# Index scores of the sparse layer, computed by pairs of heads on different array rows, four items later

### What does this kernel compute?

```python
p = rms_norm(h, norm1_g) @ w_in     # u_pool, q, c_lat, q_idx, k_idx, w_idx, cb, cc, cu, g_raw
s = jnp.einsum('bqhd,bkd->bqhk', q_idx, k_idx)             # 8 heads of 32
score = jnp.einsum('bqhk,bqh->bqk', jax.nn.relu(s), w_idx * INDEX_SCALE)
score = jnp.where(causal, score, -jnp.inf)
_, sel = lax.top_k(score, 128)
logits = jnp.einsum('bqhd,bqkd->bqhk', q, c[sel]) * ATTN_SCALE
out = jnp.einsum('bqhk,bqkd->bqhd', softmax(logits), c[sel])
```

### What was edited?

The eight items that hold index scores begin four items later, at `q` 5 (so the last is `cb` 0), and with them the sixteen items of the top search. Two heads are computed at one place: head 2k and head 2k + 1, which lie on different groups of 32 array rows, write to banks 4 and 5, and to 6 and 7; the pair stands after every fourth slice. The first pair waits in addition for `c_ready`, after which banks 6 and 7 are free. The relus wait for the pair.

```diff
--- before.py
+++ after.py
@@ -1936,7 +1936,7 @@
         last_stats = RowStats(s, h, None, "l_", junk=junk_2)
 
         units = [(t, hd) for t in range(NT) for hd in range(IDX_H)]
-        IDX_FROM, IDX_ITEMS = at["q", 1], 8
+        IDX_FROM, IDX_ITEMS = at["q", 5], 8
         TOP_FROM = IDX_FROM + IDX_ITEMS
         pairs = [(t, hd) for t in range(NT) for hd in range(AH)]
         NP = len(pairs)
@@ -2105,10 +2105,11 @@
 
             def relu(n):
                 t, hd = units[n]
-                act.wait_ge(S["scored_i"], n + 1)
+                act.wait_ge(S["scored_i"], n // 2 + 1)
                 if n >= 2:
                     act.wait_ge(S["summed"], n - 1)
-                pair = bank[:, I_BANK:I_BANK + 2, :].rearrange("p b n -> p (b n)")
+                first = I_BANK + 2 * (hd % 2)
+                pair = bank[:, first:first + 2, :].rearrange("p b n -> p (b n)")
                 act.activation(rel[:, n % 2, 0:seen(t)], pair[:, 0:seen(t)], ACT.Relu).then_inc(S["relued"], 1)
 
             def attend(n):
@@ -2226,18 +2227,21 @@
                 last.then_inc(S["item_done"], 1)
 
             def index_scores(n):
-                t, hd = units[n]
+
                 if n == 0:
                     pe.wait_ge(S["act_taken"], plan.count[at["index", 2]])
-                if n:
+                    pe.wait_ge(S["c_ready"], 1)
+                else:
                     pe.wait_ge(S["relued"], n)
-                r = slice((hd % 4) * IDX_D, (hd % 4 + 1) * IDX_D)
-                lhs = qi[r, hd // 4, t * P:(t + 1) * P]
+                t = units[n][0]
                 w0 = min(seen(t), BANK)
-                last = pe.matmul(bank[:, I_BANK, 0:w0], lhs, ki[r, 0:w0], start=True, stop=True)
-                if seen(t) > BANK:
-                    last = pe.matmul(bank[:, I_BANK + 1, 0:seen(t) - BANK], lhs, ki[r, BANK:seen(t)],
-                                     start=True, stop=True)
+                for part in (slice(0, w0), slice(w0, seen(t))):
+                    if part.start == part.stop:
+                        continue
+                    for hd in (units[n][1], units[n + 1][1]):
+                        r = slice((hd % 4) * IDX_D, (hd % 4 + 1) * IDX_D)
+                        last = pe.matmul(bank[:, I_BANK + 2 * (hd % 2) + part.start // BANK, 0:part.stop - part.start],
+                                         qi[r, hd // 4, t * P:(t + 1) * P], ki[r, part], start=True, stop=True)
                 last.then_inc(S["scored_i"], 1)
 
             def attend(n):
@@ -2290,8 +2294,8 @@
                 units_here, steps_here = list(index_units(i)), list(steps(i))
 
                 def after(kt):
-                    if units_here and kt % 2:
-                        index_scores(units_here[kt // 2])
+                    if units_here and kt % 4 == 3:
+                        index_scores(units_here[2 * (kt // 4)])
                     if steps_here and kt in (2, 5, 7):
                         attend(steps_here[(2, 5, 7).index(kt)])
 
```

### What does the profiler show before the change?

How to read it: one execution, slowest core, us unless ns; L and a number is a source line. 1 busy time by engine, 2 the same in 40 slices (tenths; PEclk the granted TensorE clock), 3 DMA queues, 4 the chain that set the end, 5 groups by cost and what they waited for, 6 DMA issues and landing times. The chain is left out here.

```text
span 2847.4 us, 34827 instructions
## 1 busy us (share of the span) xinstructions
PE 2669.3 (94%) x13237; PEld 2271.9 (80%) x13237; DVE 1479.9 (52%) x3039; ACT 940.9 (33%) x1435; POOL 968.9 (34%) x607
## 2 busy tenths in 40 slices
PE   7988677999999999999999999869998999899998
PEld 6876456888888888889999999856986677688886
DVE  1136433899765222225888888643883444333322
ACT  3115322333344222223333333243234642322222
POOL 3310020048888888504767774000340000000000
PEclk9989568999999999999999999979999999999999
DMA  4200025665557766647999999552332123233321
GB/s 152 76 8 6 1 90 171 205 205 123 147 118 210 166 145 145 150 160 266 375 364 364 362 365 366 185 167 58 83 89 60 38 67 130 70 93 99 92 94 67
DMA packets 335029, 436.52 MB, mean 153 GB/s; under 512 B 58960, under 2 KB 248304, under 8 KB 334352
## 3 DMA queue, kind: packets, MB, share of 16 engines
q1 hardware_dynamic: 275472, 366.97, 39.0%
q0 software_dynamic: 59392, 67.34, 10.3%
HBM read 366.98 MB, written 67.24 MB: 152 GB/s over the span
## 5 line engine op out<-in xcount | busy, mean ns | idle before, releaser
L1614 DVE TENSOR_TENSOR pe_wl<-pe_raw,pe_wh 128x1024 fp32r<-128x1024 f32 x272 | 353.7, 1302 | 459.2 <-ACT pe_wh L1460 459.1
L217 PE MATMUL bank<-pe_xh,pe_wh 128*128 128x512 f32 x1152 | 452.4, 393 | 9.3 <-DVE pe_wl L1614 9.3
L221 PE MATMUL bank<-pe_xh,pe_wl 128*128 128x512 f32 x1152 | 449.1, 390 | 0.0
L220 PE MATMUL bank<-pe_xl,pe_wh 128*128 128x512 f32 x1152 | 449.0, 390 | 0.0
L1399 POOL DMA_INDIRECT scratch_sums<-pe_pick,pe_cell_u x256 | 416.6, 1627 | 78.1 <-issue 77.3
L1460 ACT ACTIVATE pe_wh<-pe_raw 128x1024 fp32r<-128x1024 f32 x272 | 287.6, 1057 | 325.5 <-PE bank L221 320.8
L2333 DVE TENSOR_TENSOR s_wl<-s_raw,s_wh 128x1024 fp32r<-128x1024 f32 x143 | 198.6, 1393 | 308.0 <-ACT s_wh L2075 307.0
L217 PE MATMUL bank<-pe_hh,pe_wh 128*128 128x384 f32 x1024 | 344.6, 337 | 0.0
L221 PE MATMUL bank<-pe_hh,pe_wl 128*128 128x384 f32 x1024 | 344.1, 336 | 0.0
L220 PE MATMUL bank<-pe_hl,pe_wh 128*128 128x384 f32 x1024 | 344.1, 336 | 0.0
L217 PEld LDWEIGHTS bank<-pe_xh,pe_wh 128*128 128x128 f32 x1152 | 216.7, 188 | 53.5 <-issue 9.5
(11 more groups left out here) (443 smaller groups left out, 4722.5 us busy)
## 6 DMA issues: line engine op xcount, KB each, us to landing
pe_raw<-in_peer_u SPq DMA_DIRECT2D x128, 512.0 KB, 4.4
pe_raw<-in_peer_v SPq DMA_DIRECT2D x128, 512.0 KB, 8.0
scratch_hidden<-pe_a_out SPq DMA_DIRECT2D x128, 256.0 KB, 2.2
pe_a_in<-scratch_hidden SPq DMA_DIRECT2D x128, 192.0 KB, 5.9
s_raw<-in_w_in SPq DMA_DIRECT2D x48, 512.0 KB, 3.8
s_raw<-in_w_gate_up SPq DMA_DIRECT2D x44, 512.0 KB, 3.9
scratch_sums<-pp_zeros SPq DMA_DIRECT2D x16, 1024.0 KB, 6.1
pe_added_gate<-scratch_sums SPq DMA_DIRECT2D x32, 512.0 KB, 9.0
```

Of the source, the lines that this page charges most:

```text
L217: first = pe.matmul(out, lhs[0], rhs[0], start=start, stop=False, skip_group_check=skip)
L220: pe.matmul(out, lhs[0], rhs[1], start=False, stop=False, skip_group_check=skip)
L221: return pe.matmul(out, lhs[1], rhs[0], start=False, stop=stop, skip_group_check=skip)
L1614: dve.tensor_tensor(wl[:, i % RING, :], raw[:, i % RAW, :], wh[:, i % RING, :].bitcast(F32), ALU.subtract).then_inc(S["w_lo"], 1)
```

### How fast was the old version?

| what | value |
|---|---|
| time, median of three runs | 2847.56 us |
| the profiled execution: its own time, its span | 2849.3 us, 2847.4 us |
| mean granted TensorE clock | 0.956 |
| busy: PE, DVE, ACT, POOL | 94%, 52%, 33%, 34% |
| the index scores on TensorE, first and last start | 1921.7 us, 1998.1 us |
| PE busy from 1920 to 2120 us, granted clock there | all but 1.15 us, 1.00 |
| that 1.15 us | ahead of an index score at 1933.1 us, ended by a relu of ScalarE |
| rounds of the top search on VectorE | 2003.6 to 2095.1 us |
| convolution on GpSimd (L2058 to L2067) | 2085.6 to 2119.8 us |

### What was predicted before the run?

TensorE was taken to bound the kernel where the change acts. Savings of 5, 4.4, about 1.5 and the 1.15 us gap, together 12 us, less 2 to 3 given back, net -9, gave 2838.5 us, 8 in 10 between 2830 and 2846.

### What happened to the run time?

The kernel needs nearly the same time, 0.27% less.

The changed kernel took 2841.61 us, the median of 20 runs, against 2850.05 us for the kernel before in 20 runs beside it: a ratio of 0.9973, 95% interval 0.9966 to 0.9981, or 7.7 us less (5.4 to 9.7); the two medians themselves lie 8.4 us apart. The forecast set out from 2847.56 us, and here the kernel before itself sat 2.5 us higher. The changed kernel's profiled execution has a span of 2839.8 us against 2847.4 us.

The account below looks back on a forecast made before the run.

Parts of the forecast that it names:

- TensorE bounds this stretch: Where index scores are inserted, TensorE is busy in nearly every slice, products 0.23 us apart; a score costs its inserted price.
- the gap of 1.15 us: TensorE's one idle gap, behind the norm of the latent rows, was to go: 1.15 us.
- the 30 us at which all the scores had been priced: Price of 32 index scores on TensorE: 17.6 us of streaming and 12.8 us fixed, 30 us in all.
- Entering and leaving the small matmuls half as often: Index scores enter and leave small matmuls 16 times, not 32, at about 0.3 us each: 5 us saved.
- hidden weight loads: In the paired index scores on TensorE, hidden weight loads were to give about 1.5 us.
- Overlap of the two heads: One head's second pass runs beside the other's first: three pass times for four, a quarter of 17.6, 4.4 us saved.
- Given back: Search rounds beside GpSimd's convolution slow VectorE's weight splits; 2 to 3 us lost, with one wait in the last index items.
- The way to the other side: Heads do not overlap, leaving 5 us; VectorE late 2.7 us in four or five items, 12 us: 2854 us; slower, 0.10.

### Why was the prediction right in its result and wrong in both of its terms?

The main cause of the measured 7.7 us: the pairs of heads and the move took 16.7 us out of the stage that holds the index scores (from item `q` 0 to item `cb` 3, 102.2 us against 118.9), and two new waits of TensorE for weights, with the slower clock behind each, gave 8.1 us back (4.3 and 3.8). The forecast was 12 us gained and 2 to 3 given back, net 9, at 2838.5 us. That the net came near the 8.6 us that the stages of the two profiles show is luck: the gain was forecast nearly 5 us too small and the loss between 5 and 6 us too small.

- **TensorE bounds this stretch, so a score costs what it inserts between the products.** Held. With only the move made, the stage shrank by 1.0 us, about the gap of 1.15 us; with the pairs on top it shrank by another 15.7, about half of the 30 us at which all the scores had been priced.
- **Entering and leaving the small matmuls half as often, 5 us, and hidden weight loads, 1.5 us.** Held together: with pairs whose heads share their 32 array rows, so that they do not overlap, the stage was 6.0 us shorter than with single scores at the same place, for 6.5 forecast. No run tells the two apart.
- **Overlap of the two heads, three pass times for four, 4.4 us.** Mis-sized: 9.7 us. I had let the second pass of one head run beside the first of the other. The trace shows two of a pair's four matmul records start together (both by 1947.40 us), where with shared rows the second came 0.2 us behind the first, and so two pass times for four. A pair takes 0.44 us to the next product at 144 columns and 1.18 at 528, the same as one head before; on shared rows it took 0.68 and 2.26. The page "TensorEngine Tiling (Array Packing)" of the Trainium skill says in its section "Key Properties": "Different tiles can execute LdWeights and Matmul in parallel". The trace agrees, with 0.44 us against 0.68.
- **Given back: 2 to 3 us, where the search runs beside the convolution, and a wait in the last index items.** This is the step that failed by more. Beside the convolution the mechanism was right, and TensorE waited 1.99 us; but the sum had nothing for the clock, which then fell to 1.2 GHz for about 3 us (granted 0.76 and 0.81 in the two stretches of 4 us there), and the stage lost 3.8. In the last index items no wait came. The larger loss was not in the forecast at all: a wait of 2.45 us with 4.3 lost, beside GpSimd's pooling, three items behind the last index scores. Without the convolution the later loss went (3.9 us), without the pooling as well the earlier one (4.3 us), and the time was 0.9937 of before (0.9920 to 0.9954).
- **Why the wait beside the pooling came with the pairs and not with the move alone.** The pooling holds GpSimd for 24.4 to 24.7 us from the taking of `u` 3. The move puts the eight small operations ahead of the search beside it, where they take 5.1 us and not 1.8, and behind them VectorE has little slack: a search round of 3.8 us and a split of 1.2 in an item of 5.6. So the weights of `cc` 0 are split beside the pooling's last operation, and that split ended 25.5 us behind the pooling's start with the move alone, 25.8 with pairs on shared rows and 25.7 in the changed kernel. What differed is when TensorE was ready for them: at 26.5, 25.5 and 23.3 us. It waited 0, 0.33 and 2.45 us. With no GpSimd work the split ended only 1.1 us ahead of the products (2024.5 against 2025.6 us). Pairs without the move were not run.
- **The way to the other side** (no overlap, and VectorE late by its full excess) did not come: the pairs overlap in full.

VectorE's split reads two tensors from the on-chip memory. In the changed kernel it ended 1.1 us behind each of the six long operations of GpSimd that it met, while the search's largest-eight operations, which read one, kept 1.73 us for four beside GpSimd. The page "SBUF — State Buffer" of the Trainium skill calls the port pair that the two engines share, in its section "Who interferes with whom", "an exclusive lock"; the trace agrees for the two-input operations, by these 1.1 us.

### What carries over to other kernels?

Two fp32 matmuls of 32 rows on different array rows and banks, issued behind each other, cost no more than one (0.44 and 1.18 us in both cases here); look for such neighbours wherever TensorE is the bound. Before the gain is booked, lay the engine that feeds it against the new pace: here the weights of one item were ready 25.7 us behind a mark whatever TensorE did, while TensorE came for them 3.1 us sooner than with the move alone, and in all half of the gain went into waits. Price a wait of TensorE with what the clock can do behind it: waits of 2.45 and 1.99 us cost 4.3 and 3.8 in the changed kernel, while one of 2.0 us with the move alone cost 2.2.

### What did the runs show of the hardware that was not expected?

- Both fp32 passes of a matmul overlap with those of its neighbour on other rows: two of a pair's four records start together, and a pair of 528 columns takes 1.18 us to the next product, as one head does; on shared rows it takes 2.26.
- The clock did not fall behind every wait of one length. In the changed kernel it fell behind both waits, of 2.45 and 1.99 us, at a loss of about 1.8 us on top of each, and in the kernel without the convolution behind its one wait of 2.45 us. With the move alone and with pairs on the same rows, a wait of 2.0 us at the same place in the stream cost 2.2 us, and the granted clock stayed at 1.00 in the stretches of 4 us around it. What decides between the two stays open.
